# Key, value and query projection reordered, one key tile instead of two, and meta-token attention steps interleaved

**Trace summary.** How to read it: one execution, slowest core, us unless ns; L and a number is a source line. 1 busy time by engine, 2 the same in 40 slices (tenths; PEclk the granted TensorE clock), 3 DMA queues, 4 the chain that set the end, 5 groups by cost and what they waited for, 6 DMA issues and landing times.

```text
span 2856.1 us, 36725 instructions
## 1 busy us (share of the span) xinstructions
PE 2643.0 (93%) x14013; PEld 1971.1 (69%) x14013; DVE 1358.5 (48%) x2604; ACT 650.7 (23%) x1442; POOL 707.2 (25%) x658
## 2 busy tenths in 40 slices
PE   6999887789995999999999999999999999999998
PEld 3545683433332788568788888788886677888887
DVE  5564643411113341662656851415556843557832
ACT  2212221111112361731211101221225701111100
POOL 1421320022210000031144431134425731244420
PEclk9999998699997999799999999999987989999999
DMA  6233003489863122001122222222210011222222
GB/s 261 104 133 133 16 1 133 174 350 404 354 274 138 45 74 74 16 31 74 60 88 89 86 79 116 99 79 89 89 59 2 2 59 59 74 89 89 74 118 89
DMA packets 49484, 312.55 MB, mean 109 GB/s; under 512 B 12193, under 2 KB 14497, under 8 KB 18337
## 3 DMA queue, kind: packets, MB, share of 16 engines
q1 hardware_dynamic: 39520, 290.28, 26.3%
q0 software_dynamic: 9216, 17.85, 1.7%
q10 hardware_dynamic: 576, 2.10, 0.2%
HBM read 351.08 MB, written 16.78 MB: 129 GB/s over the span
## 4 chain that ended last, share of the span: by engine, by line
PE 62%; DVE 4%; DVEq 1%; ACT 1%; issue 1%; DMA 0%; POOL 0%; SPq 0%; ACTq 0%; POOLq 0%
PE ps L1034 32%; PE ps L523 8%; PE ps L1094 5%; PE ps L1074 4%; PE ps L1163 2%; PE ps L1071 1%; PE ps L1010 1%; PE ps L1284 1%; PE ps L1028 1%; DVE work L1828 1%; PE ps L996 1%; PE ps L1256 1%; DVE work L1831 1%; PE ps L1279 1%; DVE u L1831 1%
## 5 line engine op out<-in xcount | busy, mean ns | idle before, releaser
L523 PE MATMUL ps<-u,ring 128*128 128x264 f32 (+2 forms) x1280 | 362.3, 443 | 7.5 <-DVE u L1831 5.2
L523 PEld LDWEIGHTS ps<-u,ring 128*128 128x128 f32 x1280 | 243.2, 192 | 117.0 <-issue 81.3
L1034 PE MATMUL ps<-work,ring 128*128 128x264 f32 (+2 forms) x1172 | 274.3, 387 | 6.7 <-DVE work L1828 4.0
L1831 DVE SCALAR_TENSOR_TENSOR work<-tmp,par,work 128x528 f32<-128x528 f32 (+1 forms) x332 | 265.6, 800 | 24.7
L1828 DVE TENSOR_TENSOR work<-work 128x128 f32<-128x128 f32 (+8 forms) x466 | 240.0, 550 | 77.8 <-ACT work L1731 22.4
L1034 PEld LDWEIGHTS ps<-work,ring 128*128 128x128 f32 x1172 | 224.6, 192 | 45.4 <-DVE work L1828 4.0
L1034 PE MATMUL ps<-work 128*128 128x264 f32 (+2 forms) x1012 | 238.1, 383 | 0.0
L1034 PE MATMUL ps<-u,ring 128*128 128x264 f32 (+1 forms) x992 | 229.0, 384 | 0.0
L1034 PEld LDWEIGHTS ps<-work 128*128 128x128 f32 x1012 | 192.3, 190 | 29.8
L1034 PEld LDWEIGHTS ps<-u,ring 128*128 128x128 f32 x992 | 188.4, 190 | 30.5
L2790 POOL TENSOR_TENSOR work<-ring 128x512 f32<-128x512 f32 (+1 forms) x46 | 68.2, 1482 | 481.1 <-PE ps L1034 354.3
(11 more groups left out here) (412 smaller groups left out, 4355.5 us busy)
## 6 DMA issues: line engine op xcount, KB each, us to landing
ring<-in_stream SPq DMA_DIRECT2D x169, 1024.0 KB, 4.9
work<-in_experts SPq DMA_DIRECT2D x25, 2048.0 KB, 14.0
work<-in_experts SPq DMA_DIRECT2D x25, 1024.0 KB, 14.4
ring<-in_experts SPq DMA_DIRECT2D x7, 2048.0 KB, 14.2
ring<-in_experts SPq DMA_DIRECT2D x7, 1024.0 KB
work<-rows_out SPq DMA_DIRECT2D x4, 1024.0 KB, 8.1
h<-in_x_fm SPq DMA_DIRECT2D x1, 2048.0 KB, 10.4
rows_in<-work ACTq DMA_DIRECT2D x4, 512.0 KB, 2.6
```

Of the source, the lines that this page charges most:

```text
L523: m = pe.matmul(ps[:, 2 * (q % 2) + half, at0:at0 + cnt], ring[:, (n + b // 16) % WSLOTS, b % 16 * P:(b % 16 + 1) * P], x[:, lo:lo + cnt], ...
L1034: m = pe.matmul(ps[:, bank, 0:n], w[kk], x[kk], start=fresh and kk == 0, stop=ends and kk == len(w) - 1, skip_group_check=not fresh)
L1831: return dve.scalar_tensor_tensor(out=out, in0=x, scalar=s, in1=y, op0=op0, op1=op1)
```

**Old kernel.**

| | before |
|---|---|
| median of 3 executions | 2863.16 us (2860.32 to 2863.56) |
| span of the profiled execution (its own time is not given apart from the span) | 2856.1 us |
| TensorE busy, whole span | 93% |
| VectorE / ScalarE / GpSimd busy | 48% / 23% / 25% |
| granted TensorE clock, mean of the span | 0.946 |
| granted clock, 1140 to 1146 us (end of the projection) | 1.00 |
| granted clock, 1180 to 1190 us | 0.73 |
| granted clock, 1190 to 1200 us | 1.00 |

**Reference program.**

```python
proj = u @ w_in                                   # u: 528 x 1024
gate, xr, q, k, v = split(proj, [1024, 2048, 3072, 3200])
xr = causal_dwconv(xr, conv_w, conv_b)
y_a = gelu(gate) * rg_lru(xr, w_a, b_a, w_x, b_x, lam)
# every query sees the 16 meta tokens and the last 128 tokens; ALiBi penalty, one sink logit per head
s_band = q @ k_band * scale - slope * dist        # masked
s_meta = q @ k_meta * scale - slope * min(dist, 128)
p = softmax over (s_band, s_meta, sink)
y_b = p_band @ v_band + p_meta @ v_meta
out = concat(y_a, y_b) @ w_out
```

**Modification.** Keys and values are projected ahead of the queries. The two key heads are projected once, as two 64-column matmuls that write the two partition halves of one PSUM tile; ScalarE copies each half to its place, and two DMAs copy them to the other partition half. The weight units of this stage are loaded in the new order. The value transposes are done before query tile 3, the first scores between the two halves of the last query tile. In the attention order, the eight steps of the meta tokens follow one by one after pairs of steps of c = 1 and c = 2.

```diff
+IN0_LOADED = [U0["in0"] + u for u in [*range(8), 12, 13, *range(8, 12)]]
+ATT = [x for hp in range(0, Q_TILES, 2) for x in ((1, hp), (1, hp + 1), (0, hp // 2))]
+ATT += [x for hp in range(0, Q_TILES, 2) for x in ((2, hp), (2, hp + 1), (0, (Q_TILES + hp) // 2))]
+ATT += [(c, hp) for c in (3, 4) for hp in range(Q_TILES)]
...
-            for t in range(2 * LRU, 2 * LRU + Q_TILES + 3):
-                in0(t)
-                if t == 2 * LRU:
-                    lru_gates(LRU - 1)
-            pe.wait_ge(sem("tile_read"), q0 + 27 + 2)
-            pe.wait_ge(sem("lru_sig"), LRU)
-            for c, (lo, n) in enumerate(CH2):
-                m = pe.transpose(ps[0:n, 4 + c // 4, c % 4 * P:(c % 4 + 1) * P], v_fm[:, lo:lo + n], ident)
-            m.then_inc(sem("router_done"), 1)
-            ATT = [(c, hp) for c in range(len(CH2)) for hp in range(Q_TILES)]
...
-            scores(0)
+            unit_wait(n0 + 8)
+            pe.wait_ge(sem("tile_read"), q0 + 2 * LRU + 1)
+            for s in range(2):
+                for k in range(DT):
+                    for e in range(2):
+                        b = (n0 + 8) % WSLOTS, P * (DT * e + k)
+                        m = pe.matmul(ps[HEAD * e:HEAD * (e + 1), 2 * ((q0 + 2 * LRU) % 2) + s, 0:HALF],
+                                      ring[:, b[0], b[1]:b[1] + HEAD], u[:, k, s * HALF:(s + 1) * HALF],
+                                      start=(k == 0), stop=(k == DT - 1), tile_position=(0, HEAD * e))
+            m.then_inc(sem("tile_done"), 2)
+            lru_gates(LRU - 1)
+            unit_wait(n0 + 9)
+            in0_heads(2 * LRU + 1, n0 + 9, lambda x, k: x[:, P * k:P * (k + 1)], q0 + 2 * LRU + 2)
+            for i in range(Q_TILES):
+                if i % 2 == 0:
+                    unit_wait(n0 + 10 + i // 2)
+                if i == 3:
+                    v_turned()
+                in0_heads(2 * LRU + 2 + i, n0 + 10 + i // 2, lambda x, k: x[:, P * (8 * (i % 2) + k):P * (8 * (i % 2) + k + 1)],
+                          q0 + 2 * LRU + 2 + i + 2,
+                          (lambda: scores(0)) if i == Q_TILES - 1 else None)
...
+            q = q0 + 2 * LRU
+            act.wait_ge(sem("tile_done"), q + 2)
+            act.activation(halves(k_fm[0:HEAD, 0, :]), pair2(q)[0:HEAD], ACT.Copy)
+            act.activation(halves(k_fm[HEAD:P, 1, :]), pair2(q)[HEAD:P], ACT.Copy).then_inc(sem("tile_read"), 2)
+            act.wait_ge(sem("tile_read"), q + 4)
+            act.dma_start(k_fm[HEAD:P, 0, :], k_fm[0:HEAD, 0, :]).then_inc(sem("lru_loaded"), 16)
+            act.dma_start(k_fm[0:HEAD, 1, :], k_fm[HEAD:P, 1, :]).then_inc(sem("lru_loaded"), 16)
+            lru_functions(LRU - 1)
+            tile_copy(q + 2, v_fm, bank=q + 1)
```

More of the change, by code:

```diff
@@ L93, in _fours, with _lru_kv_q @@
     return 2 * (u // 4 + 1) if u < 12 else u // 2 + 1
+def _lru_kv_q(u):
+    return 2 * (u + 1) if u < 9 else 2 * u + 1
 STAGES = [("mod1", _MOD1, 0, None), ("in1", 10 + _MOD2, 20, None), ("glu", 1, 4, lambda u: 4), ("out1", 4, 8, _two),
-          ("in0", 14, 27, lambda u: min(2 * (u + 1), 27)), ("out0", 8, 8, _pairs),
+          ("in0", 14, 27, _lru_kv_q), ("out0", 8, 8, _pairs),
           ("up0", 22, 44, _two), ("down0", 16, 8, _fours),
@@ L395, in load_unit @@
                     sp.wait_ge(sem(name), count)
-                sp.dma_start(ring[:, slot, :], a["stream"][n]).then_inc(sem(f"unit_loaded{slot}"), 16)
+                m = IN0_LOADED[n - U0["in0"]] if U0["in0"] <= n < U0["out0"] else n
+                sp.dma_start(ring[:, slot, :], a["stream"][m]).then_inc(sem(f"unit_loaded{slot}"), 16)
             def stream_first(stage):
@@ L407, in stream_rest @@
                 trips = max(units, 0) // WSLOTS
-                if trips > 1 and stage != "in1":
+                if trips > 1 and stage not in ("in1", "in0"):
                     per = ENDED[n0][1] - ENDED[n0 - WSLOTS][1]
@@ L949, in _, with in0_heads, v_turned @@
                     lru_gates(i - 1)
-            for t in range(2 * LRU, 2 * LRU + Q_TILES + 3):
-                in0(t)
-                if t == 2 * LRU:
-                    lru_gates(LRU - 1)
-            pe.wait_ge(sem("tile_read"), q0 + 27 + 2)
-            pe.wait_ge(sem("lru_sig"), LRU)
-            for c, (lo, n) in enumerate(CH2):
-                m = pe.transpose(ps[0:n, 4 + c // 4, c % 4 * P:(c % 4 + 1) * P], v_fm[:, lo:lo + n], ident)
-            m.then_inc(sem("router_done"), 1)
-            ATT = [(c, hp) for c in range(len(CH2)) for hp in range(Q_TILES)]
+            def in0_heads(t, n, block, free, between=None):
+                pe.wait_ge(sem("tile_read"), free)
+                for s in range(2):
+                    for k in range(DT):
+                        m = pe.matmul(ps[:, 2 * ((q0 + t) % 2) + s, 0:HALF], block(ring[:, n % WSLOTS, :], k),
+                                      u[:, k, s * HALF:(s + 1) * HALF], start=(k == 0), stop=(k == DT - 1))
+                    if s == 0 and between is not None:
+                        between()
+                m.then_inc(sem("tile_done"), 1)
+            def v_turned():
+                pe.wait_ge(sem("tile_read"), q0 + 2 * LRU + 3 + 2)
+                pe.wait_ge(sem("lru_sig"), LRU)
+                for c, (lo, n) in enumerate(CH2):
+                    m = pe.transpose(ps[0:n, 4 + c // 4, c % 4 * P:(c % 4 + 1) * P], v_fm[:, lo:lo + n], ident)
+                m.then_inc(sem("router_done"), 1)
             def scores(n):
@@ L967, in scores @@
                 lo, cnt = CH2[c]
+                if n == 0:
+                    pe.wait_ge(sem("tile_read"), q0 + 2 * LRU + 3 + Q_TILES - 1 + 2)
+                    pe.wait_ge(sem("lru_loaded"), 64)
+                if n == 1:
+                    pe.wait_ge(sem("tile_read"), q0 + 2 * LRU + 3 + Q_TILES + 2)
                 if n >= 2:
@@ L1552, in _, with tile_copy @@
             q0 = Q0["in0"]
-            def tile_copy(q, out, func=ACT.Copy, scale=1.0):
+            def tile_copy(q, out, func=ACT.Copy, scale=1.0, bank=None):
                 act.wait_ge(sem("tile_done"), q + 1)
-                act.activation(halves(out), pair2(q), func, scale=scale).then_inc(sem("tile_read"), 1)
+                act.activation(halves(out), pair2(q if bank is None else bank), func, scale=scale).then_inc(sem("tile_read"), 1)
             def lru_functions(i):
@@ L1583, in _ @@
                     lru_functions(i - 1)
-            for t in range(Q_TILES):
[L1585 to L1596, removed]
+            q = q0 + 2 * LRU
[7 more added lines that the diff above has]
+            tile_copy(q + 2, v_fm, bank=q + 1)
+            for t in range(Q_TILES):
+                tile_copy(q + 3 + t, q_fm[:, t, :], scale=HEAD ** -0.5, bank=q + t)
+                if t == 2:
+                    act.wait_ge(sem("router_done"), 2)
+                    act.activation(v_tok[0:META, 0, :], ps[0:META, 4, 0:P], ACT.Copy)
+                    act.activation(v_tok[:, 1:4, :], ps[:, 4, P:].rearrange("p (c n) -> p c n", c=3), ACT.Copy)
+                    act.activation(v_tok[:, 4, :], ps[:, 5, 0:P], ACT.Copy).then_inc(sem("v_read"), 1)
             for n in range(len(ATT) + 2):
@@ L2772, in _ @@
                     gather_expert(2 * s + 7)
-            for n in range(len(CH2) * Q_TILES):
-                c, hp = n // Q_TILES, n % Q_TILES
+            for n, (c, hp) in enumerate(ATT):
                 cnt = CH2[c][1]
```

**After the run.** New time over old: 0.9976, so close to no change.

| | before | after |
|---|---|---|
| median of 20 executions each | 2860.93 us (2855.89 to 2866.92) | 2853.90 us (2845.62 to 2862.35) |
| ratio after / before, 95% interval | | 0.9976 (0.9967 to 0.9985) |
| span of the profiled execution | 2856.1 us | 2852.0 us (its own time 2853.76) |
| start of the first tile behind the LRU's (a query tile before, the key tile after) to the end of the projection | 80.3 us | 74.6 us |
| from there to VectorE's first sum of the output product | 98.3 us | 99.3 us |

The ratio means 6.9 us less (4.3 to 9.4). The last three lines follow the two profiled executions through the part that was changed: 264.1 us before, 257.7 us after, 6.4 us less.

The account below looks back on a forecast made before the run. TensorE was taken to bound the projection and, at half clock, the steps of c = 1; 7.1 - 1.2 + 2, about 8 us saved, gave 2855 us, with 2845 to 2861 us in 8 cases of 10.

Parts of the forecast that it names:

- One key tile less is worth 7.1 us: Projection: removing one of two key tiles takes 7.1 us off the path, a 64-column pair costing one full matmul.
- Value transposes and first scores moved into the projection give back about 1.2 us: Projection: this work moves into TensorE's gapless part and costs about 1.2 us of the saving.
- The clock falls all the same: First softmax: TensorE still idles about as long as the 2.81 us before, so its granted clock falls.
- The aside that a whole clock would bring 10 us more: Steps of c = 1: at whole clock, eight steps of 2.98 us shrink towards ScalarE's 1.7 us, 10 us more saved.
- Spreading the meta steps nets 2 us: Attention: spreading removes a latency-bound start; moved steps cost about their own time where VectorE and ScalarE bind; net 2 us.
- The path to a slower kernel: Projection and c = 2: key pairs run serially, clock returns only at c = 3, costing 5 us: 2869 us; slower 0.06.

**Why the forecast came close though one of its terms missed.**

The forecast was 2855 us, 8 us less than the 2863.16 us then known; the kernel took 2853.9 us against 2860.93 us, 6.9 us less (4.3 to 9.4). The main cause is the removed key tile: from the end of the LRU's tiles to the end of the projection the trace went from 80.3 to 74.6 us, 5.7 us less, and with the key tile computed a second time, in the new order, the projection took 7.1 us more and the whole kernel 2863.99 us, no faster than before (ratio 1.0015, 0.9998 to 1.0033). That the time itself lies only 1.1 us from the forecast is in part luck: the kernel before turned out 2.2 us faster than its first three executions, one term missed, and parts that the forecast did not count moved too.

**One key tile less is worth 7.1 us: held.** It rested on TensorE running the projection without a gap and on two 64-column matmuls sharing the array. The key tile of 64 narrow records took 7.34 us, against 7.28 us for a full tile of 32 in the trace before. The Trainium skill, "TensorE: Matmul & The Clock Gate", Part 3: Packing small matmuls, says that matmuls at different tile positions can run concurrently in the array. The trace agrees: 64 records one after the other, at the 0.223 us of a full one, would have taken about 14.3 us by estimate.

**Value transposes and first scores moved into the projection give back about 1.2 us: held.** 7.1 less the 5.7 us measured leaves 1.4 us. The two key copies, their DMAs and the last LRU functions stalled nothing. The forecast counted this work only where it went: where it came from, between the end of the projection and the first transposes of a finished softmax, the time fell from 4.94 to 3.70 us (to 3.32 us with the old attention order).

**The clock falls all the same: held, but the reason given was not enough.** TensorE waited 2.34 us for the first softmax (2.81 before) and the clock went to 0.50. The forecast put the fall down to this wait. With the wait filled by idle matmuls the clock fell all the same, some 3.5 us later, came back ten microseconds later, and the kernel took 2864.99 us; why it falls without the wait stays open. The aside that a whole clock would bring 10 us more was not reached in any run.

**Spreading the meta steps nets 2 us: missed.** This is the term that was mis-sized. From the last projection matmul to VectorE's first sum of the output product the trace went from 98.3 to 99.3 us, 1.0 us more. With the old attention order put back and all else kept, the kernel took 2853.86 us, the same. The 2 us were an estimate that no row gave. I had counted a meta step (an attention step of the meta tokens) at full clock at about its own time, which on VectorE is 0.91 us; it added 1.83 us there, since a group of two steps of the second query block (c = 2) and one meta step took 6.76 us and two steps of c = 2 alone 4.93 us. The meta step's scores are done in 0.22 us, and TensorE then waits 1.25 us in each group for the division of the first long step, which VectorE does only after the second one's maximum. With all meta steps put among those of c = 1, where TensorE at half clock is the limit, each added 1.02 us. So, against the old order, the spread saved 4.0 us up to c = 2 and paid back 4.3 us in c = 2.

**What made the sum come out close all the same.** Between the attention and the last tiles of the output product the traces show 1.7 us less (85.5 to 83.8 us). Before, TensorE reached that product at full clock, ran ahead, waited 3.61 us for VectorE's sums, and its clock fell: the next 16 records took 5.51 instead of 3.72 us. After, it came at half clock and did not wait. The variants with the old attention order, with all meta steps in c = 1 and with the key tile computed twice also show 83.8 us there; the one with idle matmuls in the first wait, in which TensorE waited 5.54 us for the sums, shows 86.4 us. So the 1.7 us hang on where the clock stood; I do not count them as a sure part of the gain. Ahead of the changed part the execution after was 0.6 us shorter, behind it 2.9 us longer.

**The path to a slower kernel** (key pairs one after the other, clock back only at c = 3) took no part: the key pairs overlap (7.34 us for the tile), and the clock was back by 1176 us, with half of the steps of c = 2 still to come.

**What to carry to other kernels.**

Matmul work taken out of a gapless TensorE stretch came off that stretch one for one here, and a pair of 64-column matmuls cost what one full matmul cost. Before filling a latency-bound stretch with steps of another size, look at how the engines stand where the filling goes: where TensorE alone was the limit a short step added 1.02 us, where three engines were close to balance 1.83 us, because TensorE's next transposes waited for a long step's division. Before keeping TensorE busy to hold its clock, look whether the stretch behind would hold it: here a later fall also meant a later return.

**What was not expected of the hardware.**

- With the wait for the first softmax filled, the granted clock fell with TensorE busy 3.20 of 4 us and no wait above 0.80 us, after 2.49 us of gapless idle matmuls; and it stayed at half through 10 us in which TensorE was busy 9.74 us.
- The clock's return is not fixed to a step. It came at about 1185 us both before and with the old order put back, although the same steps stood 6.4 us earlier in the second. With the key tile computed twice it came at about 1189 us, some 14.5 us later than after the change (about 1175 us), and there the steps too stood 14.7 us later. Each step of c = 2 at half clock takes 3.4 us or more, against 2.47 us at full clock.
- A late start of TensorE can be free and an early one cost time: ahead of VectorE's 16.2 us of sums, the executions in which TensorE came at full clock and waited 3.61 or 5.54 us took 1.7 and 2.6 us longer for the product than the one that came at half clock and did not wait. A wait of 1.34 us, in the variant with all meta steps in c = 1, cost nothing.
